# Prompt attention: values stationary in two column halves, the result copied and turned back

## The edit

The product takes the values as the stationary operand and the probabilities as the moving one; head 0 writes partitions 0 to 63 and head 1 partitions 64 to 127 of the bank, channels by queries. ScalarE copies that to `o_cols`. A new item `attend_back`, placed just before the store, transposes it on TensorE into a second `misc` bank, from which VectorE copies as it did before.

```diff
+                stage("attend_back", i, back)()
+                stage("attend_store", i, None)()
...
-                out.append(stage("attend_store", i - 3, None))
+                out.append(turned_back(i - 3))
...
+    o_cols = at("o_cols", R_Q + 4096, [P, 2, P])
...
+                elif it.kind == "attend_pv":
+                    q, j = it.pv[it.i], it.i
+                    act.wait_ge(misc_ready, q + 1)
+                    if (it.g, j) in back_before:
+                        act.wait_ge(misc_ready, back_before[it.g, j] + 1)
+                    act.activation(o_cols[:, j % 2, :], misc(q)[:, 0:P], ACT.Copy).then_inc(left(q), 1)
...
-                elif it.kind == "attend_pv":
-                    step, q = 16 * it.g + it.i, it.pv[it.i]
+                elif it.kind == "attend_back":
+                    step, q = 16 * it.g + it.i, it.back[it.i]
                     dve.wait_ge(misc_ready, q + 1)
                     dve.tensor_copy(o_tile(step)[:, 0:128], misc(q)[:, 0:128]).then_inc(left(q), 1)
...
-                    for h in range(2):
-                        for c in range(n):
-                            mm = pe.matmul(misc(q)[:, h * DH:h * DH + DH], pt[:, j % 2, (h * n + c) * P:(h * n + c) * P + P],
+                    for c in range(n):
+                        for h in range(2):
+                            mm = pe.matmul(misc(q)[h * DH:h * DH + DH, 0:P],
                                            v_toks[g % 2][:, sb + 1 - n + c, (2 * a + h) * DH:(2 * a + h + 1) * DH],
-                                           start=(c == 0), stop=(c == n - 1))
+                                           pt[:, j % 2, (h * n + c) * P:(h * n + c) * P + P],
+                                           start=(c == 0), stop=(c == n - 1), skip_group_check=True)
                     mm.then_inc(misc_ready, 1)
+                elif it.kind == "attend_back":
+                    q = it.back[it.i]
+                    misc_evacuated(pe, it.pv[it.i])
+                    misc_slot(q)
+                    pe.transpose(misc(q)[:, 0:P], o_cols[:, it.i % 2, :], ident).then_inc(misc_ready, 1)
```

More of the change, by code:

```diff
@@ L158 @@
     pv: object = None
+    back: dict = None
     b: int = 0
@@ L358, in attention @@
     def attention(g):
-        qk, tr, pv = {}, {}, {}
+        qk, tr, pv, back = {}, {}, {}, {}
         def stage(kind, i, slots):
@@ L365, in place, with turned_back @@
                     slots[i] = take("misc", 2 if kind == "attend_qk" else 1)
-                items.append(Item(kind, g=g, i=i, qk=qk, tr=tr, pv=pv))
+                items.append(Item(kind, g=g, i=i, qk=qk, tr=tr, pv=pv, back=back))
+            return place
+        def turned_back(i):
+            def place():
+                stage("attend_back", i, back)()
+                stage("attend_store", i, None)()
             return place
@@ L931, in build_trunk @@
         unit_end = {}
-        attends = [it for it in plan if it.kind == "attend_store"]
+        backs = [it for it in plan if it.kind == "attend_back"]
+        back_before = {(it.g, it.i): old.back[old.i] for old, it in zip(backs, backs[2:])}
         dense_items = [it.of or it for it in plan if it.kind in ("project", "down") or it.begins]
@@ L1808, in _ @@
                     step, sb, a = 16 * g + j, j // 2, j % 2
-                    misc_evacuated(act, it.pv[j])
+                    misc_evacuated(act, it.back[j])
                     rows = d_o[g][:, 132 * a:132 * a + 132]
```

## What the kernel has to compute

```python
s = jnp.einsum('znqhd,znkhd->znhqk', qb, kk).astype(jnp.float32) * (Dh ** -0.5) + bias[None, None]
s = jnp.where(mask[None, :, None], s, -jnp.inf)
lse = jax.nn.logsumexp(s, axis=-1)
p = jnp.exp(s - lse[..., None])
o = jnp.einsum('znhqk,znkhd->znqhd', p.astype(v.dtype), vv)
```

## Where the time went without the edit

| | |
|---|---|
| time, median of 3 runs | 2411.08 us (2409.86 to 2411.45) |
| span of the profiled execution | 2404.5 us |
| the profiled execution's own time | not recorded apart from the three runs |
| PE busy | 2353.1 us (98%) |
| DVE, ACT, POOL busy | 53%, 30%, 33% |
| 173 to 495 us: PE, DVE, ACT busy | 304.14, 182.16, 116.92 of 322 us |
| PE share of the chain that ended last | 77% |

### One profiled run, no edit

The page is one execution under the profiler, slowest core; times in us unless marked ns, Lnnn a source line. Parts: engine busy times, 40 slices in busy tenths (PEclk is TensorE's granted clock), DMA queues, the critical chain, the costliest instruction groups (busy, mean ns, idle before and its releaser), DMA issues.

```text
span 2404.5 us, 40632 instructions
## 1 busy us (share of the span) xinstructions
PE 2353.1 (98%) x17143; PEld 2241.9 (93%) x17143; DVE 1270.1 (53%) x2529; ACT 720.9 (30%) x1154; POOL 784.4 (33%) x652
## 2 busy tenths in 40 slices
PE   7999999999999999999999999999999999999998
PEld 5997888678999999999999999988999999999998
DVE  5367743567645555544556321546655555444556
ACT  5122234426322222222224311144522222222224
POOL 3221111213344443343333342122443334443441
PEclk9999999999999999999999999999999999999999
DMA  9424343861222122222222688311111111111111
GB/s 307 169 69 134 113 147 104 300 232 36 71 88 88 54 88 71 79 80 89 88 71 71 219 275 299 125 37 36 36 53 53 37 52 46 43 53 54 53 54 73
DMA packets 163985, 249.35 MB, mean 104 GB/s; under 512 B 6164, under 2 KB 150825, under 8 KB 162526
## 3 DMA queue, kind: packets, MB, share of 16 engines
q1 hardware_dynamic: 150762, 179.29, 22.8%
q0 software_dynamic: 4784, 63.31, 7.6%
q10 hardware_dynamic: 8260, 4.15, 0.6%
HBM read 228.04 MB, written 62.54 MB: 121 GB/s over the span
## 4 chain that ended last, share of the span: by engine, by line
PE 77%; DVE 1%; ACT 1%; POOL 0%; issue 0%; ACTq 0%; DVEq 0%
PE ps L2909 33%; PE ps L2938 11%; PE ps L2939 11%; PE ps L2940 11%; PE ps L3100 4%; PE ps L3054 3%; PE ps L3235 1%; PE ps L3123 1%; PE ps L3427 0%; POOL w_slot L2708 0%; PE ps L3270 0%; DVE x L1924 0%; PE ps L3144 0%; PE ps L3137 0%; DVE tmp L2498 0%
## 5 line engine op out<-in xcount | busy, mean ns | idle before, releaser
L2909 PE MATMUL ps<-h_hi,w_slot 128*128 128x352 f32 x2112 | 538.8, 329 | 2.9 <-DVE acc_s L2015 1.4
L2699 POOL TENSOR_TENSOR w_slot<-w_raw,w_slot 128x512 fp32r<-128x512 f32 x240 | 315.2, 1345 | 581.8 <-DVE w_sum L2082 543.3
L2909 PE MATMUL ps<-f_hi,w_slot 128*128 128x352 f32 x1920 | 467.4, 323 | 0.0
L2014 DVE SCALAR_TENSOR_TENSOR x<-ps,mod,x 128x704 f32<-128x704 f32 (+1 forms) x384 | 270.5, 746 | 287.8 <-PE ps L2909 287.5
L2909 PEld LDWEIGHTS ps<-h_hi,w_slot 128*128 128x128 f32 x2112 | 371.7, 189 | 21.8 <-issue 18.7
L2938 PE MATMUL ps<-h_hi,w_slot 128*128 128x264 f32 x1280 | 364.8, 285 | 0.0
L2939 PE MATMUL ps<-h_lo,w_slot 128*128 128x264 f32 x1280 | 364.1, 284 | 0.0
L2940 PE MATMUL ps<-h_hi,w_slot 128*128 128x264 f32 x1280 | 362.8, 283 | 0.0
L2909 PE MATMUL ps<-h_lo,w_slot 128*128 128x352 f32 x1056 | 340.2, 322 | 0.0
L2909 PEld LDWEIGHTS ps<-f_hi,w_slot 128*128 128x128 f32 x1920 | 334.0, 188 | 4.1 <-issue 4.1
L2685 POOL TENSOR_TENSOR w_slot<-w_raw,w_slot 128x512 fp32r<-128x512 f32 x132 | 176.1, 1361 | 481.6 <-ACT w_slot L1432 472.8
(11 more groups left out here) (397 smaller groups left out, 3524.7 us busy)
## 6 DMA issues: line engine op xcount, KB each, us to landing
w_raw<-in_ada_w SPq DMA_DIRECT2D x48, 1024.0 KB, 5.4
w_raw<-in_ffn_w_gate_up SPq DMA_DIRECT2D x44, 1024.0 KB, 5.1
out_kv_sample<-in_cache_b_kv POOLq DMA_DIRECT2D x8, 4088.0 KB, 21.5
w_raw<-in_ffn_w_down SPq DMA_DIRECT2D x22, 1024.0 KB, 4.9
w_raw<-in_e_w_in SPq DMA_DIRECT2D x11, 1024.0 KB, 5.5
w_raw<-in_o_w_in SPq DMA_DIRECT2D x10, 1024.0 KB, 17.3
cache<-in_cache_b_kv SPq DMA_DIRECT2D x16, 512.0 KB, 6.5
out_kv_sample<-in_cache_b_kv POOLq DMA_DIRECT2D x8, 1016.0 KB, 8.7
```

Of the source, the lines that this page charges most:

```text
L2014: dve.scalar_tensor_tensor(dst, src, g, dst, ALU.mult, ALU.add)
L2699: pool.tensor_tensor(w_slot[slot_of(it.raw)][:, c], w_raw[it.raw.slot][:, c], w_slot[it.hi[0]].bitcast(F32)[:, c], ALU.subtract).then_inc( ...
L2909: mm = pe.matmul(big(t)[:, b, 0:BLK], wt, xt[:, k, b * BLK:b * BLK + BLK], start=(k == 0 and n == 0), stop=(k == K - 1 and n == 2))
```

## Measured

Run time went up by 1.5%.

The changed kernel took 2445.36 us (median of 4 runs, 2439.16 to 2448.19); the kernel before, in the same comparison, 2410.47 us. The ratio is 1.0153, with a 95% interval of 1.014 to 1.0166: slower by 1.5%, about 35 us. The profiled execution was the longest of the four, so the two spans differ by a little more, 2446.2 against 2404.5 us.

What follows compares the result with a forecast made beforehand. The prediction took TensorE as the bound from about 178 to 487 us. Product -1, shared shape changes -2, transposes +5 and waits about 0 to 1 made +2 us: 2413 us, 8 times in 10 between 2406 and 2421.

Steps and rivals of the forecast that it cites:

- TensorE is the bound, so its own time is what counts: From about 178 to 487 us: TensorE busy 304 of 322 us, so the 48 new ScalarE copies should hide.
- the product costs about 1 us less, or 3 with shared changes of shape: Value products: 22 two-tile and 26 one-tile pairs sum to -1 us; twenty before the conditioning products may share, counted -2.
- The change of shape: Switching TensorE's array shape, in and out, around a pair of value products: 0.29 us a pair.
- 48 transposes cost 5 us on TensorE: The new step's transposes, all on TensorE, at 0.11 us an instruction: +5 us.
- waits for a bank or for ScalarE are 0 to 3 us, most of them in group 2: Added waits, mostly in group 2 with little dense work between steps: 0 to 3 us, about 0 to 1 in the sum.
- The strongest way to the other side: Every shape change paid in full, each turn back waiting for its bank or copy: about 2419 us; slower had chance 0.33.

## Afterwards

### Why the prediction was wrong

The forecast was 2413 us and no change that matters; it came out at 2445, slower by 1.5%.

**The main cause.** The change puts a transpose at the end of each attention step, and the result is copied out and stored only behind it, just ahead of the next scores. That makes TensorE wait in two ways, and its idle time in groups 0 and 1 grew from 15.0 to 46.5 us.

The first is the store. The stores feed a ring of four output rows, and VectorE's row maximum writes into the row of four steps before. With the store issued 0.11 us ahead of the next scores instead of 1.5, VectorE stood for it 29.7 us in these groups, up from 11.5, and what it does behind it, above all the leaving of the bank of the conditioning rows, came late for TensorE. With eight rows instead of four, and nothing else changed, the changed kernel took 2424.5 us instead of 2445.4, while the same edit gave the kernel before 4 us (2402.8 instead of 2406.9). In the profiled executions the distance between the two kernels at the end of group 1 fell from 36.8 to 20.7 us. So the ring is some 16 us of the loss. The clock is counted in that: with eight rows the changed kernel had 3 us at the lower level there instead of 17, the kernel before none instead of 7.

The second is the bank of the transpose. The next scores need both banks, and they waited 16.3 us in all until VectorE had copied the turned result. With eight rows and one dense piece moved in between the transpose and the scores, this wait shrank to 1.9 us, and at the 27th of the 32 steps the kernel was 2.8 us behind the kernel before with eight rows (374.0 against 371.2 us), where eight rows alone had left 13.1.

**Step: TensorE is the bound, so its own time is what counts.** This step failed. TensorE was busy for 304 of 322 us there, but other engines stood close behind it: VectorE already waited for the store 13 times. TensorE's busy time grew by 4.6 us and the span by 41.7.

**Step: the product costs about 1 us less, or 3 with shared changes of shape.** Right in direction, and near in size. With the new product alone, and no turning back, the kernel took 2403.2 us against 2407.3, a gain of 4 us. Sixteen instructions take 1.02 us instead of 1.70. The change of shape was put at 0.29 us a pair; by the trace it is some 0.25 (0.09 ahead of the pair, 0.16 in the 0.59 us of a two-tile pair), and the old product cost a little more than was reckoned (0.93 us for a two-tile pair ahead of the conditioning products, not 0.85).

**Step: 48 transposes cost 5 us on TensorE.** Not measured by itself. The busy time grew by 4.6 us, but the saving of the product is in that, and so are 10 us more at the clock's lower level, which cost an estimated 4.5 us. What counts is what the transposes bring with them: with the old product and the turning back the kernel took 2451.8 us, 44.5 us over the kernel before.

**Step: waits for a bank or for ScalarE are 0 to 3 us, most of them in group 2.** This is the term that failed, in size and in place. Group 2, with five banks and eight rows, is not where the time went: 36.8 of the 41.7 us of span lie ahead of its first sample score. In groups 0 and 1 the step takes one bank more of two, and it takes it directly ahead of the scores, which need both. TensorE waited there 16.3 us for VectorE's copy, where it had not waited before, and 14.6 us for the bank of the conditioning rows, up from 6.1. The store behind the copy was not in the forecast at all.

**The strongest way to the other side**, put at 2419 us, had the right direction and named banks and copies, but not the store behind the copy.

**Two single edits that gave little.** With a dense piece moved in between the transpose and the scores, and four rows kept, the scores' wait shrank from 16.3 to 2.0 us, and the kernel still took 2440.6 us. With ScalarE copying the turned result, and so nothing of VectorE's ahead of the copy, it took 2441.2. In both, VectorE's wait for the store grew, to 37.9 and 32.6 us. But the moved piece did bring the 27th step forward by 11 us; half of that was lost again in the last six steps of group 1, which took 66.7 us instead of 61.4.

**What stays open.** With eight rows and the moved piece the kernel took 2421.1 us, still 18 us above the kernel before with eight rows (2402.8). Of this, 15.7 us lie in groups 0 and 1, and of these 12.2 in the last six steps, which took 63.5 us instead of 51.3. TensorE was idle there 11.2 us instead of 3.5, and for 6.1 us of it a transpose waited for ScalarE's copy of the product, which stood once behind two long activations and a table load. The clock was at its lower level for 7 us of these steps and for none in the kernel before with eight rows, some 3 us by the same estimate. That this copy on another engine, or these activations at another place, would give the time back was not tried. More banks were not tried either: all eight PSUM banks are taken in these groups.

### What to carry to other kernels

A step added between a result and its store costs more than its own time when the store feeds a ring: ask for each buffer in turn who waits for it to come free, how long ahead of need it comes free now, and which engine stands still meanwhile with other work behind the wait. An engine at 94% busy does not show that it is the only bound; a wait of another engine that comes again and again, here 13 times 0.9 us, marks a buffer that any delay will make dearer. Run the experiment's edit on the kernel before as well: it took the ring's share of the loss from 21 us to some 16. And when an experiment removes the wait that the trace names but not the time, compare the starts of the steps one by one: the time may have come back in one part and gone again in another.

### What the runs showed of the hardware

Matmuls in the two column halves, f32, 128 moving columns, went at 0.064 us an instruction (16 in 1.02 us) against 0.106 for full-width ones that move 64 columns.

TensorE's granted clock fell to its lower level for 6.8 us at 382.8 us of the changed kernel, inside a gap in which TensorE stood idle for 3.0 us (380.5 to 383.5). Dense matmuls then started 0.29 us apart instead of 0.16. In groups 0 and 1 the lower level came to 7 us before, 17 us after, and 3 us in the changed kernel with eight rows.

A store of 66 KB from SBUF to DRAM took 3.4 us from issue to landing in the median, 1.6 at the least and 6.0 at the most, in groups 0 and 1 of the changed kernel. The Trainium skill, "DMA: Bandwidth & Descriptors", Anatomy of one DMA, puts a fixed part of about 2.0 us on a transfer issued from GpSimd, whatever its size; these stores are issued by ScalarE, and the least of them, 1.6 us, lies below that, the median well above. The rule of the Trainium skill, "DMA: Bandwidth & Descriptors", Rules for kernel authors, to issue early and to wait late is what the added transpose breaks here: the store left 0.11 us ahead of the next scores instead of 1.49.
